# A hybrid decoder layer on one core: the Z projection cut into pieces and moved into the doubling, its fine levels packed, and a decay row copied by a transfer

### Which function is being tuned?

```python
def gated_head_rmsnorm(o, z, w, n_heads):
    ...
    return (y * jax.nn.silu(zh)).reshape(b, s, -1)

def gated_deltanet_mixer(q, k, v, a, b_logit, a_log, dt_bias):
    ...
    gc = jnp.cumsum(to_chunks(g), axis=-1)
    ...
    diff = gc[..., :, None] - gc[..., None, :]
    dec = jnp.where(incl, jnp.exp(jnp.where(incl, diff, 0.0)), 0.0)
    kk = jnp.einsum('nbhtk,nbhsk->nbhts', kc, kc)
    a_mat = jnp.where(strict, bc[..., :, None] * kk * dec, 0.0)
    rhs = jnp.concatenate([kc * (bc * jnp.exp(gc))[..., None], vc * bc[..., None]], axis=-1)
    sol = lax.linalg.triangular_solve(a_mat, rhs, left_side=True, lower=True, unit_diagonal=True)
    ...
    qk = jnp.einsum('nbhtk,nbhsk->nbhts', qc, kc) * dec
    qg = qc * jnp.exp(gc)[..., None]
    ...

o_hg = hgrn2_mixer(hq, hf, hi, lower_bounds[l])
o_hg = gated_head_rmsnorm(o_hg, hg, hgrn_onorm_w[l], HG_HEADS)
```

### What was edited?

The weight blocks come in the order F, Q, VF, Gq, Gk, Gv, Z, Gz. VF takes the place that Z had in TensorE's order, Gq that of VF, Gk that of Gq; the transposed keys and the products KK and QK come ahead of the output products OH. The Z projection is done last, in eight parts of two slices (six products) each, between the products of the first five levels of the doubling. Those levels keep X, its transpose and the first product packed: of each chunk only the 32 columns of its diagonal blocks, so 128x128 elements for four chunks where there were 128x512. At the end of the fifth level the packed blocks are spread into the full X. The products GR are gone: once in each half the cumulated decays are transposed and stored to memory, and a transfer brings each head's rows back to all partitions.

```diff
         KSQ = X_
+        XK, YK = (Y_[:, i * NC * BLK:(i + 1) * NC * BLK].rearrange("p (c i) -> p c i", i=BLK) for i in range(2))
+        PK = PP[:, 0:NC * BLK].rearrange("p (c i) -> p c i", i=BLK)
...
@@ -325,6 +341,12 @@
                         t.wait("wlo", b)
                         t.hold()
                         load(head, b)
+                        if b == 2:
+                            t.wait_last("zg")
+                            sp.wait_ge(N.sem["grw"], half * 16 + 16)
+                            t.hold()
+                            sp.dma_start(c4(GB), a["grow"].rearrange("(c h) t -> h c t", h=HEADS)[bass.ds(head, 1)]
+                                         .rearrange("h c t -> (h c) t").partition_broadcast(P)).then_inc(S.sem["gb"], 16)
...
-                            t.done(A(gs(PP, g), bank_at[("P", l, g)][:], ACT.Copy), "P")
+                            if l < 5:
+                                t.done(A(PK[:, g * CPG:(g + 1) * CPG], bank_at[("P", l, g)][:, 0:CPG * BLK]
+                                         .rearrange("p (c i) -> p c i", i=BLK), ACT.Copy), "P")
+                            else:
+                                t.done(A(gs(PP, g), bank_at[("P", l, g)][:], ACT.Copy), "P")
...
@@ -501,7 +530,7 @@
                     split(3)
                     decays(1)
                     t.wait("cum", 1)
-                    project_out("Z", "thZ", H["lf"], ACT.Tanh, scale=0.5)
+                    project_out("VF", "vf", H["lf"])
...
@@ -516,61 +545,63 @@
                     t.wait("D", 6)
                     t.wait("qhat", 2)
                     t.done(A(H["kl"][:], H["d1"][:], ACT.Exp, scale=-1.0), "EL")
-                    t.wait("zh", 2)
-                    project_out("VF", "vf", H["lf"])
+                    project_out("Gq", "rawq", raw["q"], off=HALO)
+                    first_tap(0)
                     split(5)
                     project_out("V", "v", H["v"])
-                    project_out("Gq", "rawq", raw["q"], off=HALO)
-                    first_tap(0)
-                    project_out("KL", "klt", KLT)
-                    split(6)
                     t.wait("conv", 3)
                     t.done(A(tmp["q"], conv["q"], ACT.Tanh, scale=0.5), "thc")
                     project_out("Gk", "rawk", raw["k"], off=HALO)
                     first_tap(1)
-                    project_out("GR", "egr", EGR, ACT.Exp)
-                    split(7)
+                    project_out("KL", "klt", KLT)
+                    t.wait("gb", 16)
+                    for g in range(NG):
+                        t.done(A(gs(EGR, g), gs(GB, g), ACT.Exp), "egr")
+                    split(6)
                     t.wait("c2", 1)
                     for g in range(NG):
                         t.done(A(gs(QSQ, g), gs(conv["q"], g), ACT.Square, scale=P * EPS ** 0.5), "sqc")
+                    t.wait("conv", 6)
+                    t.done(A(tmp["k"], conv["k"], ACT.Tanh, scale=0.5), "thc")
+                    t.wait("dm", 2)
+                    for g in range(NG):
+                        t.done(A(gs(DECT, g), gs(DM, g), ACT.Exp), "dx")
+                    copies(0, "rawv", raw["v"][:, HALO:HALO + GRP], bank_at[("Gv", 0)][:], need="pGV")
+                    for g in range(NG):
+                        t.wait("pKT", g + 1)
+                        t.done(A(gs(KSQ, g), bank_at[("KT", g)][:], ACT.Square), "ksq")
                     t.wait_last("outh")
                     for g in range(NG):
                         t.wait("pOH", g + 1)
                         t.done(A(gs(H["o"], g), ps[6 + g][:], ACT.Copy), "oh")
                         t.done(A(gs(H["kh"], g), ps[6 + g][:], ACT.Square), "sqh")
...
-                        t.done(A(gs(DECT, g), gs(DM, g), ACT.Exp), "dx")
-                    copies(0, "rawv", raw["v"][:, HALO:HALO + GRP], bank_at[("Gv", 0)][:], need="pGV")
 
                     use(LN_EXP)
-                    for g in range(NG):
-                        t.wait("pNH", g + 1)
-                        t.done(A(gs(H["kh"], g), bank_at[("NH", g)][:], ACT.Ln, scale=1.0 / P, bias=col(COL_EPS)), "lnh")
-                    for g in range(NG):
-                        t.wait("pKT", g + 1)
-                        t.done(A(gs(KSQ, g), bank_at[("KT", g)][:], ACT.Square), "ksq")
                     t.wait("kss", 2)
                     t.done(A(KN[:, K_HR], KN[:, K_SS], ACT.Ln, bias=col(COL_EPS4)), "kln")
                     t.wait("kln", 1)
                     t.done(A(KN[:, K_HR], KN[:, K_HR], ACT.Exp, scale=0.5, bias=col(COL_HALF)), "khr")
+                    for g in range(NG):
+                        t.wait("pNH", g + 1)
+                        t.done(A(gs(H["kh"], g), bank_at[("NH", g)][:], ACT.Ln, scale=1.0 / P, bias=col(COL_EPS)), "lnh")
                     for g in range(NG):
                         t.wait("lnh", g + 1)
                         t.done(A(gs(H["kh"], g), gs(H["kh"], g), ACT.Exp, scale=-0.5), "rh")
                     use(TANH_EXP)
                     copies(1, "rawv", raw["v"][:, HALO + GRP:HALO + HALF], bank_at[("Gv", 1)][:], need="pGV")
                     first_tap(2)
+                    split(7)
                     for l in range(4):
                         solve_out(l)
                     t.wait("conv", 9)
                     t.done(A(tmp["v"], conv["v"], ACT.Tanh, scale=0.5), "thc")
                     solve_out(4)
-                    split(8)
+                    project_out("Z", "thZ", H["lf"], ACT.Tanh, scale=0.5)
                     solve_out(5)
                     project_out("WT", "nw", NW, scale=-1.0)
...
@@ -740,13 +772,35 @@
 
                         h = SOLVE_LEVELS[l + 1]
                         for g in range(NG):
-                            if l < 5:
+                            if l < 4:
                                 t.wait("pX", 2 * l + g + 1)
                                 t.hold()
-                                t.done(merge(V, X_, g, l + 1, False, half_data(bank_at[("X", l, g)][:], h, False)), "X")
-                                if l < 4:
-                                    t.wait("X", 2 * l + g + 1)
-                                    t.done(V.transpose(gs(Y_, g), gs(X_, g)), "yt")
+                                pairs = lambda ap: ap.rearrange("p c (b w) -> p c b w", w=2 * h)[:, :, :, 0:h]
+                                mk = msk[:, M_CMP + 16 * l:M_CMP + 16 * (l + 1)].rearrange("p (b w) -> p b w", w=h)
+                                t.done(V.copy_predicated(
+                                    pairs(XK[:, g * CPG:(g + 1) * CPG]), mk.unsqueeze(1).to_broadcast([P, CPG, 16 // h, h]),
+                                    pairs(bank_at[("X", l, g)][:, 0:CPG * BLK].rearrange("p (c i) -> p c i", i=BLK))), "X")
+                                t.wait("X", 2 * l + g + 1)
+                                t.done(V.transpose(YK[:, g * CPG:(g + 1) * CPG].rearrange("p c i -> p (c i)"),
+                                                   XK[:, g * CPG:(g + 1) * CPG].rearrange("p c i -> p (c i)")), "yt")
+                            elif l == 4:
+                                if g == 0:
+                                    t.wait("xz", 1)
+                                    for q in range(NG):
+                                        t.hold()
+                                        mk = msk[:, M_BLK:M_BLK + P].rearrange("p (b i) -> p b i", i=BLK).unsqueeze(1)
+                                        t.done(V.copy_predicated(
+                                            gs(X_, q).rearrange("p (c b i) -> p c b i", c=CPG, i=BLK),
+                                            mk.to_broadcast([P, CPG, P // BLK, BLK]),
+                                            XK[:, q * CPG:(q + 1) * CPG].unsqueeze(2)
+                                            .to_broadcast([P, CPG, P // BLK, BLK])), "xd")
+                                t.wait("pX", 2 * l + g + 1)
+                                t.wait("xd", g + 1)
+                                for b in (0, 64):
+                                    last = V.tensor_copy(
+                                        c4(gs(X_, g))[b + 32:b + 64, :, b:b + 32],
+                                        bank_at[("X", l, g)][b + 32:b + 64, 0:CPG * BLK].rearrange("p (c i) -> p c i", i=BLK))
+                                t.done(last, "X")
                             else:
                                 t.wait("pY", g + 1)
                                 t.hold()
...
                     level(1)
-                    for g in range(NG):
-                        silu(g, "zh", H["zh"], H["lf"], "Z")
                     level(2)
                     split(4)
                     level(3)
@@ -785,6 +837,13 @@
                     split(5)
                     for j in range(1, TAPS):
                         conv_tap(0, j)
+                    conv_silu(0)
+                    for j in range(1, TAPS):
+                        conv_tap(1, j)
+                    for g in range(NG):
```

(163 more changed lines are left out.)

22 lines of the change are left out of this document (8 added, 14 removed).

### What does the profiler show before the change?

The page is one execution under the profiler, slowest core; times in us unless marked ns, Lnnn a source line. Parts: engine busy times, 40 slices in busy tenths (PEclk is TensorE's granted clock), DMA queues, the critical chain, the costliest instruction groups (busy, mean ns, idle before and its releaser), DMA issues. The chain is left out here.

```text
span 2409.7 us, 46754 instructions
## 1 busy us (share of the span) xinstructions
PE 2094.8 (87%) x16154; PEld 1674.7 (69%) x16154; DVE 1529.1 (63%) x2561; ACT 1137.0 (47%) x1829; POOL 381.9 (16%) x364
## 2 busy tenths in 40 slices
PE   5989979899879899798998599956999999999950
PEld 4877868778758778687787388845777777666630
DVE  5674655746566646557366366775777776766657
ACT  5444534544354445345343323313666665555546
POOL 0201102011002021020110000002333332222200
PEclk9989979899789799798897799977999999999975
DMA  3101101011111011010110454425999999999969
GB/s 111 44 28 45 36 20 53 28 36 45 44 64 36 28 45 36 19 54 21 38 42 15 165 166 141 146 105 234 360 367 362 361 369 365 354 353 352 343 228 369
DMA packets 96444, 362.85 MB, mean 151 GB/s; under 512 B 18480, under 2 KB 34992, under 8 KB 71728
## 3 DMA queue, kind: packets, MB, share of 16 engines
q1 hardware_dynamic: 68656, 293.59, 33.7%
q0 software_dynamic: 20736, 41.99, 4.5%
q10 hardware_dynamic: 6912, 25.17, 2.6%
HBM read 327.12 MB, written 67.11 MB: 164 GB/s over the span
## 5 line engine op out<-in xcount | busy, mean ns | idle before, releaser
L907 PE MATMUL ps<-hT_hi,W_hi 128*128 128x512 f32 x1024 | 420.0, 410 | 15.4 <-issue 15.4
L909 PE MATMUL ps<-hT_hi,W_lo 128*128 128x512 f32 x1024 | 404.3, 395 | 1.1 <-issue 1.1
L908 PE MATMUL ps<-hT_lo,W_hi 128*128 128x512 f32 x1024 | 403.7, 394 | 0.0
L1792 DVE TENSOR_TENSOR e_w_lo<-e_wgu,e_w_hi 128x1024 fp32r<-128x1024 f32 x192 | 230.3, 1222 | 139.0 <-ACT e_w_hi L1738 130.8
L1738 ACT ACTIVATE e_w_hi<-e_wgu 128x1024 fp32r<-128x1024 f32 x192 | 198.0, 1056 | 188.0 <-DMA e_wgu<-in_w_up 101.7
L1855 PE MATMUL e_gu<-e_w_hi,e_x_hi 128*128 128x512 f32 x512 | 226.8, 443 | 10.2 <-DVE e_x_lo L1799 10.2
L907 PEld LDWEIGHTS ps<-hT_hi,W_hi 128*128 128x128 f32 x1024 | 196.2, 192 | 54.8 <-issue 20.4
L909 PEld LDWEIGHTS ps<-hT_hi,W_lo 128*128 128x128 f32 x1024 | 195.0, 190 | 44.5 <-issue 2.7
L908 PEld LDWEIGHTS ps<-hT_lo,W_hi 128*128 128x128 f32 x1024 | 196.0, 191 | 34.2
L1857 PE MATMUL e_gu<-e_w_hi,e_x_lo 128*128 128x512 f32 x512 | 201.4, 393 | 0.0
L1856 PE MATMUL e_gu<-e_w_lo,e_x_hi 128*128 128x512 f32 x512 | 200.6, 392 | 0.0
(11 more groups left out here) (366 smaller groups left out, 4272.3 us busy)
## 6 DMA issues: line engine op xcount, KB each, us to landing
e_wgu<-in_w_gate SPq DMA_DIRECT2D x48, 1024.0 KB, 9.4
e_wgu<-in_w_up SPq DMA_DIRECT2D x48, 1024.0 KB, 20.5
e_wd<-in_w_down SPq DMA_DIRECT2D x48, 1024.0 KB, 15.3
W<-in_w_proj SPq DMA_DIRECT2D x65, 512.0 KB, 3.7
k_wgu<-in_w_gate SPq DMA_DIRECT2D x16, 1024.0 KB, 9.0
k_wgu<-in_w_up SPq DMA_DIRECT2D x16, 1024.0 KB, 19.9
k_wd<-in_w_down SPq DMA_DIRECT2D x16, 1024.0 KB, 14.7
c_y<-tmp_y SPq DMA_DIRECT2D x16, 1024.0 KB, 15.5
```

The source lines that it names most:

```text
L907: mm(out, l_hi, r_hi, start=(k == 0), stop=False)
L908: mm(out, l_hi, r_lo, start=False, stop=False)
L909: return mm(out, l_lo, r_hi, start=False, stop=(k == KD - 1))
L1792: V.tensor_tensor(by_gate(part_of(w_lo, q)), raw_part(i, q), by_gate(part_of(w_hi, q)).bitcast(F32), ALU.subtract).then_inc(E["wlo"], 1)
```

### How fast was the old version?

| | us |
|---|---|
| median of 3 runs | 2413.75 (2411.98 to 2420.5) |
| profiled execution | 2411.33 (span 2409.7) |
| TensorE busy | 2094.8 (87%) |
| VectorE busy | 1529.1 (63%) |
| ScalarE busy | 1137.0 (47%) |
| GpSimd busy | 381.9 (16%) |

### What did the forecast say?

TensorE was taken to set the pace where the change acts. Z 11.0 plus decay products 1.8 minus waits 3 gives 9.8 us a head, 78 us in all; a better clock may add 1 a head: 2331 us, 2298 to 2375.

### Did it help?

The edit saved 3.1% of the run time.

| | before | changed |
|---|---|---|
| median | 2412.86 us (4 runs) | 2339.1 us (2336.79 to 2341.64, 4 runs) |
| ratio | | 0.9693, 95% interval 0.9662 to 0.9723 |

The account below looks back on a forecast made before the run.

Parts of the forecast that it names:

- 11.0 us of the Z projection and 1.8 us of decay products come off the full stretch ahead of the doubling: Before the doubling, TensorE busy throughout at full clock: moving Z and removing decay products saves 11.0 and 1.8 us a head.
- Waits of about 3 us for the key convolution and the start of the doubling: Before the doubling: 12.8 us leave while VectorE keeps its work, so new waits give back 3 us a head or so.
- The doubling keeps its length: In the doubling: Z parts of 1.37 us fill the gaps; a level stays near 4 us, as today.
- A better clock may add 1 us a turn: TensorE's clock: if it improves, it may add 1 us a head to the gain of 9.8 us.
- The reason given for the packing: In five levels of the doubling: copies and transposes keep a quarter of the elements, so VectorE should fit under TensorE.
- The transfer did more than was counted: Decay rows: removing the products saves 1.8 us a head; the transfer, issued early, should land long before it is needed.
- The feared case: In the doubling: clock stays 0.5, Z parts take 22 us, 4.3 us lost a head, 2448 us; slower given 0.04.

### Why the prediction held, and where its steps did not

The prediction was 2331 us (2298 to 2375), and 2339.1 us were measured. The time fits better than the steps do: two errors of opposite sign nearly cancel. Averaged over the eight turns, the fine levels of the doubling grew by 7.7 us (18.8 to 26.5), where the forecast's sum had 3 us for new waits and nothing more; the step behind them, the sixth level and the products up to the chunk loop, shrank by 4.1 us (11.6 to 7.4), where the sum had at most 1 us for a better clock. The two misses are 4.7 and 3.1 us a turn. That they offset each other is luck.

**The main cause.** The Z projection went from TensorE's full stretch into the doubling, in eight pieces, where it fills TensorE's waits and the clock stays up. With Z in one piece ahead of the doubling and all else as changed, the kernel took 2395.5 us, ratio 0.9881 to the kernel before, against 0.9684 for the changed kernel: 48 of the some 76 us. The second cause is the transfer in place of the decay products. With the products put back into the changed kernel, behind the state products, it took 2372.5 us, ratio 0.9815, 32 us more. The two prices are each measured by undoing one thing in the changed kernel and need not add up: 16 of the 32 us are a wait that the kernel before did not have. The packing is worth nothing that can be measured while the pieces are there: with it undone, 0.9688.

**"11.0 us of the Z projection and 1.8 us of decay products come off the full stretch ahead of the doubling": right.** The stretch from the end of the attention product AF to the doubling went from 36.45 to 23.74 us, by 12.7.

**"Waits of about 3 us for the key convolution and the start of the doubling": right in size, wrong in cause.** There was no wait for the key convolution, although VectorE was busy for 22.27 of 23.74 us. There was one of 3.83 us (the hole) at the doubling's first level, in each of the eight turns, and not for VectorE, which the prediction had counted, but for ScalarE, whose queue it had not read: 5.1 us of exponentials, table load, copy, tap and weight split stood ahead of two copies of 0.42 us together. With the copies of the first two levels moved forward alone the kernel took 2312.3 us, ratio 0.9549, 33 us less.

**"The doubling keeps its length": wrong.** In the turn looked at, its fine levels grew from 19.03 to 26.03 us. Levels without the hole last 4.66 us with two pieces (300.84 to 305.50), 3.60 and 3.24 us with one, where 4 us and less was forecast; a piece takes 1.59 us from its first product to the next small one, not 1.37. Three levels of 4.66 and the last two make 20.8 us, so the growth is 1.8 us of full levels and 5.2 us of the hole and of the slow clock behind it.

**"A better clock may add 1 us a turn": badly undersized.** Before, TensorE's granted clock fell during the partly idle doubling (0.60 on average over the fine levels), and in six of the eight turns the step behind it ran at 0.50, that is at 1.2 GHz, and took 12.25 us; in the other two the clock was 0.77 and the step took 9.5 us. With the pieces TensorE goes on at 2.4 GHz (1.00) and the step takes 7.41 us in every turn. With Z in one piece ahead, TensorE was idle for 6.2 of the 17.5 us of the levels, and the step took 9.4 to 12.3 us, 11.1 on average. So of the 6.2 us a turn that the pieces gave against that kernel, 3.7 came from the clock behind the doubling and 2.5 from the doubling itself, as long as the hole was in it. The stretch from which the prediction read the doubling, 299.4 to 326 us at a mean clock of 0.65, ended 8.7 us before the chunk loop, so the slow step behind the levels was not read apart. The Trainium skill says in "TensorE: Matmul & The Clock Gate", section "What's actually happening", that the throttled clock is the default and activity lifts the throttle. The traces agree with it in 0.50 behind the partly idle levels and 1.00 behind the filled ones, over the same products.

**The reason given for the packing was not needed.** The prediction held that smaller copies and transposes were what let VectorE fit under TensorE. At full size VectorE and ScalarE had 7.3 us more work in the levels of a turn, and the levels took 27.1 us on average against 26.5 and 26.8 in two profiles of the changed kernel. No run undid the packing in the kernel without the hole or with Z in one piece; what it is worth there is open.

**The transfer did more than was counted.** The prediction priced it at the products' own 1.8 us a turn. In the changed order it also spares a wait. The transfer has the rows in SBUF long before VectorE reads them (issued at 204.85 us, landed after at most 6.3 us, first read by VectorE at 266.70 us), while the products bring them late, and then VectorE's in-order queue holds back a merge that TensorE needs for a free PSUM bank: 2.05 us a turn with the products behind the state products. With the products ahead of them the wait was another one, and the kernel took 2371.4 us (0.9802). The kernel before has neither wait: there VectorE did the merge (at 271.08 us) ahead of the decay difference (at 286.38 us), and the whole Gk projection stood between. That this order is what hid the late rows is a reading of the trace; no run tested it.

**The feared case**, a clock at 0.5 all through the doubling and 2448 us, did not come: the clock in the filled levels was 0.87 to 0.93, and 1.00 in most turns once the hole was smaller.

### What carries over to other kernels?

When TensorE's steady work is cut up to fill the gaps of a latency-bound stage, price the stage behind it too: keeping the clock up there was worth 3.7 of the 6.2 us a turn that the pieces gave here. Look at more than one turn, and at a second profile of the same kernel, before pricing a microsecond: the same step took 12.25 us in six turns and 9.5 us in two, and the same levels 26.03 us in one profile and 27.32 us in the next. Read the queue of every engine that stands in the filled stage's first loop, not only of the busiest one; an in-order engine with 5 us of unurgent work ahead of a 0.4 us copy cost 33 us. Shrinking operations that have become hidden brings nothing (0.9688 against 0.9684), and a product moved off TensorE can also be worth the wait that its late result would cause.

### What did the runs show of the hardware?

- The same products behind the doubling took 12.26 us at a granted clock of 0.50, 9.48 us at 0.77 and 7.41 us at 1.00. In the kernel before, TensorE had been idle for 7.7 of 19.0 us of small products ahead of the first of these; in the changed kernel it was idle for 4.6 of 26.0 us, most of it in one hole, and its clock over that stretch was 0.93.
- A quarter of the elements does not give a quarter of the time: ScalarE's copy went from 0.60 to 0.28 us for 128x512 to 128x128, VectorE's transpose from 0.71 to 0.31 us.
- ScalarE's table load took 1.28 us and the next instruction started at once (288.17 + 1.28 = 289.45, start at 289.46). The Trainium skill, "ScalarE: Activation LUTs", section "What ACT_TABLE_LOAD costs", has 1283 ns for the load, which the trace confirms, and a drain of about 1380 ns more for a switch to a different set. No such drain shows in this trace: the instruction ahead ends at 288.15 and the load starts at 288.17. Here the measurement decides.
